# Layout of the convolution scratch, and the groups of block 0, in a bidirectional hybrid encoder layer

## The diff under test

The scratch of convolution results is laid out by chunk of 128 channels, position in the window and window, so that a store writes one long run for each partition; the load of a tile gathers eight runs of 256 bytes for each row and is cut where a window ends. The wait of `c_stats` counts the parts. In block 0 the numbers of groups in the eight `u` slots change from 0,2,2,2,2,2,3,3 to 0,2,3,3,2,3,1,2.

```diff
--- before.py
+++ after.py
@@ -86,7 +86,7 @@
     out_d = nc.dram_tensor("out", [S, D], F32, kind="ExternalOutput")
     hT_d = nc.dram_tensor("hT_scratch", [NB, 128, KD, TB], BF16)
     G_d = nc.dram_tensor("glu_scratch", [GROWS, D], BF16)
-    C_d = nc.dram_tensor("conv_scratch", [WIN * NW, D], BF16)
+    C_d = nc.dram_tensor("conv_scratch", [NB, WIN, NW, CCH], BF16)
     yb_d = nc.dram_tensor("yb_scratch", [NB, 2, 128, KD // 2, TB], BF16)
     R_d = nc.dram_tensor("taps_scratch", [128, RCOLS], BF16)
 
@@ -131,10 +131,16 @@
     def conv_slots(i):
 
         if i == 0:
-            return [0] * 4, [0] + [2] * 5 + [3] * 2
+            return [0] * 4, [0, 2, 3, 3, 2, 3, 1, 2]
         if i == NB - 1:
             return [0] * 4, [0] * 8
         return [3, 2 + (i < 5), 3, 2], [1] * 8
+
+    def C_parts(t):
+
+        r0 = NW * WIN - (t + 1) * 128
+        cuts = [r0] + [r for r in range(r0 + 1, r0 + 128) if r % WIN == 0] + [r0 + 128]
+        return list(zip(cuts, cuts[1:]))
 
     conv_at, k = {}, 0
     for i in range(NB):
@@ -464,7 +470,7 @@
 
             def store_C(ch):
                 sp.wait_ge(s_cev, GPC * (ch + 1))
-                sp.dma_start(out=bass.AP(C_d, (NW - 1) * WIN * D + ch * CCH, [[D, WIN], [-WIN * D, NW], [1, CCH]]),
+                sp.dma_start(out=bass.AP(C_d, ch * WIN * NW * CCH, [[NW * CCH, WIN], [CCH, NW], [1, CCH]]),
                              in_=Gw[0:WIN, ch % 2, :, :]).then_inc(st_C[ch % 2], 16)
 
             def load_wout(j):
@@ -479,7 +485,12 @@
                 if t >= 4:
                     sp.wait_ge(s_cn, t - 3)
                 r0 = NW * WIN - (t + 1) * 128
-                sp.dma_start(out=Ct[:, t % 4, :], in_=C_d.ap()[r0:r0 + 128, :]).then_inc(ld_C[t % 4], 16)
+                for a, b in C_parts(t):
+                    w, p = NW - 1 - a // WIN, a % WIN
+                    sp.dma_start(out=Ct[a - r0:b - r0, t % 4, :].rearrange("p (a b) -> p a b", b=CCH),
+                                 in_=bass.AP(C_d, (p * NW + w) * CCH,
+                                             [[NW * CCH, b - a], [WIN * NW * CCH, NB], [1, CCH]])
+                                 ).then_inc(ld_C[t % 4], 16)
 
             def load_yb(i):
                 for h in range(2):
@@ -1233,7 +1244,7 @@
 
             def c_stats(t):
                 sl = t % 2
-                ve.wait_ge(ld_C[t % 4], 16 * (t // 4 + 1))
+                ve.wait_ge(ld_C[t % 4], 16 * sum(len(C_parts(n)) for n in range(t % 4, t + 1, 4)))
                 for u in range(2):
                     ve.bn_stats(out=cst[:, sl, u, :], in_=Ct[:, t % 4, 512 * u:512 * u + 512]).then_inc(s_cbn, 1)
                 ve.wait_ge(s_cbn, 2 * (t + 1))
```

## The computation

```python
def conv_group(a, a_glu, a_gate, conv_w, conv_b, ln_g, ln_b):
    a = a * jax.nn.sigmoid(a_glu)
    a = lax.conv_general_dilated(            # depthwise, 31 taps, centred
        a, conv_w.astype(a.dtype), window_strides=(1,),
        padding=[(CONV_HALF, CONV_HALF)],
        dimension_numbers=("NWC", "WIO", "NWC"),
        feature_group_count=D_CONV) + conv_b
    a = jax.nn.silu(layer_norm(a, ln_g, ln_b))
    return a * jax.nn.silu(a_gate)

def gmlp_group(u, v, b_gate, ln_g, ln_b, w_s, b_s):
    v = layer_norm(v, ln_g, ln_b)            # 128-position chunks, 8 heads
    v = einsum("hpq,bnqhd->bnphd", w_s, v) + b_s
    return u * v * jax.nn.silu(b_gate)

h = rms_norm(x, norm_g) * (1.0 + scale) + shift        # scale, shift, gate from c
a, a_glu, a_gate, u, v, b_gate = split(h @ w_in)
y = concatenate([conv_group(...), gmlp_group(...)]) @ w_out
out = rms_norm(x + gate * y, final_g)
```

## The kernel as it stood

| | before |
| --- | --- |
| time, median of 3 runs | 1019.42 us (1018.83 to 1022.18) |
| the profiled execution's own time | 1020.67 us |
| its span (core 4, the slowest) | 1019.1 us |
| spans of the other cores | 1010.7 to 1018.3 us |
| mean granted TensorE clock, core 4; core 2 (1018.3 us); others | 0.990; 0.992; 0.993 to 0.996 |
| TensorE matmul busy | 969.0 us (95%) |
| VectorE busy, ScalarE busy | 551.0 us (54%), 419.0 us (41%) |
| packets moved, and those under 512 bytes | 128465, 82246 |
| chain that ended last, TensorE's share | 92% |

### Profiler output for the unedited kernel

How to read it: one execution, slowest core, us unless ns; L and a number is a source line. 1 busy time by engine, 2 the same in 40 slices (tenths; PEclk the granted TensorE clock), 3 DMA queues, 4 the chain that set the end, 5 groups by cost and what they waited for, 6 DMA issues and landing times.

```text
span 1019.1 us, 17989 instructions; the slowest of 8 cores (1010.7 to 1019.1 us)
## 1 busy us (share of the span) xinstructions
PE 969.0 (95%) x5837; PEld 481.8 (47%) x5944; DVE 551.0 (54%) x1052; ACT 419.0 (41%) x722; POOL 92.3 (9%) x157
## 2 busy tenths in 40 slices
PE   0699999999999999989999999999999999999997
PEld 0444444444445555545555554454444444444443
DVE  4653435445336766656666766674553735436243
ACT  2452443443326536444535442245244242442512
POOL 2000101101100000000001000010100101001000
PEclk9889999999999999999999999999999999999999
DMA  8995699898768899788959874464646345472342
GB/s 270 327 315 180 190 239 187 231 241 188 183 180 242 225 249 233 240 283 189 264 169 238 254 205 94 135 212 171 195 150 224 130 160 174 151 249 85 126 144 105
DMA packets 128465, 204.51 MB, mean 201 GB/s; under 512 B 82246, under 2 KB 90438, under 8 KB 121208
## 3 DMA queue, kind: packets, MB, share of 16 engines
q1 hardware_dynamic: 123624, 186.32, 60.9%
q0 software_dynamic: 2304, 8.39, 6.1%
q10 hardware_dynamic: 2448, 8.65, 2.3%
HBM read 160.99 MB, written 50.74 MB: 208 GB/s over the span
## 4 chain that ended last, share of the span: by engine, by line
PE 92%; DMA 3%; issue 1%; SPq 1%; DVE 1%; ACT 1%; POOL 0%; POOLq 0%; DVEq 0%; ACTq 0%
PE ps L778 32%; PE ps L829 22%; PE ps L743 20%; PE ps L879 9%; PE ps L770 2%; DMA sb_ada<-w_mod 2%; PE ps L724 2%; PE ps L805 1%; PE ps L787 1%; PE ps L711 1%; DMA sb_T<-taps_scratch 1%; SPq L445 1%; PE ps L758 1%; DVE sb_accq L1125 0%; ACT sb_hT L929 0%
## 5 line engine op out<-in xcount | busy, mean ns | idle before, releaser
L778 PE MATMUL ps<-sb_hT,sb_wb 128*128 128x512 bf16 x992 | 234.9, 381 | 2.7 <-ACT sb_vhat L1068 0.7
L743 PE MATMUL ps<-sb_wa,sb_hT 128*128 128x512 bf16 x937 | 207.9, 379 | 2.1 <-ACT sb_hT L929 0.9
L743 PEld LDWEIGHTS ps<-sb_wa,sb_hT 128*128 128x128 bf16 x960 | 93.2, 98 | 112.3 <-issue 3.0
L778 PEld LDWEIGHTS ps<-sb_hT,sb_wb 128*128 128x128 bf16 x1024 | 94.0, 98 | 97.1 <-issue 2.8
L829 PE MATMUL ps<-sb_wout,sb_ybt 128*128 128x512 bf16 (+1 forms) x516 | 120.6, 376 | 0.2
L829 PE MATMUL ps<-sb_wout,sb_sga 128*128 128x512 bf16 (+1 forms) x501 | 119.2, 376 | 1.0
L879 PE MATMUL ps<-sb_wb,sb_hT 128*128 128x512 bf16 x495 | 112.2, 379 | 1.9 <-DVE sb_ub L1362 1.0
L778 PE MATMUL ps<-sb_hT,sb_wg 128*128 128x512 bf16 x502 | 111.1, 379 | 0.5
L1200 DVE SCALAR_TENSOR_TENSOR sb_Gt<-sb_th,ps 128x512 bf16<-128x512 bf16 x64 | 43.7, 686 | 111.3 <-PE ps L743 107.5
L967 ACT ACTIVATE sb_Gp<-sb_Gw 128x336 bf16<-128x336 bf16 x128 | 94.2, 775 | 2.2 <-DMA sb_Gw<-glu_scratch 2.2
L1079 ACT ACTIVATE sb_sgb<-ps 128x512 bf16<-128x512 f32 x64 | 38.2, 597 | 136.2 <-PE ps L778 136.1
(11 more groups left out here) (88 smaller groups left out, 886.5 us busy)
## 6 DMA issues: line engine op xcount, KB each, us to landing
sb_T<-taps_scratch SPq DMA_DIRECT2D x32, 1024.0 KB, 10.6
sb_xt<-x SPq DMA_DIRECT2D x32, 512.0 KB, 9.8
sb_hT<-hT_scratch SPq DMA_DIRECT2D x16, 1024.0 KB, 10.4
sb_xres<-x SPq DMA_DIRECT2D x32, 512.0 KB, 4.6
out<-sb_xres SPq DMA_DIRECT2D x31, 512.0 KB, 2.9
sb_Gw<-glu_scratch SPq DMA_DIRECT2D x8, 1344.0 KB, 14.0
conv_scratch<-sb_Gw SPq DMA_DIRECT2D x8, 1029.0 KB
sb_ada<-w_first SPq DMA_DIRECT2D x16, 512.0 KB, 18.0
```

The costliest lines, as they stand in the source:

```text
L743: mm = pe.matmul(ps[:, b, :], lhsT=hT[:, (t // 4) % 2, j, (t % 4) * 128:(t % 4) * 128 + 128], rhs=wa[:, s, j, 512 * u:512 * u + 512], star ...
L778: mm = pe.matmul(ps[:, b, :], lhsT=w[:, j, c * 128:(c + 1) * 128], rhs=hT[:, n % 2, j, :], start=(j == 0), stop=(j == KD - 1))
```

## Forecast, written ahead of the run

TensorE was taken to bound the kernel nearly everywhere. Gains of 2.9 + 1.8 + 1.0 = 5.7 us on the slowest core, partly taken by the next, left about 4.7 off 1019.42: 1014.7 us, between 1010.5 and 1019.0.

## Timing with the edit

About level: a run takes 0.2% less time than it did.

The changed kernel takes 1017.83 us (median of 18 runs, 1016.14 to 1080.19), beside 1019.62 us for the kernel before on the same chips (18 runs). The ratio is 0.998, with a 95% interval of 0.9973 to 0.9988: a gain of about 0.2%, or 2 us. The forecast was a gain of 4.7 us. Medians here are over all executions, while a ratio leaves out those in which the cores of one half of the chip ran slow at a lower clock, such as the 1080.19.

A forecast was written before the change was run, and what follows sets the result against it.

The forecast's parts named there:

- The bound: TensorE bounds the kernel nearly everywhere; it loses 2.9 us to a taps load, 1.8 to the clock, 1.0 to `ub`.
- Tap loads behind them on the same queue should land sooner. I take the whole 2.9 + 1.8 us as gone.: Second phase, slowest core: stores in long runs let tap loads behind them land sooner, ending the 2.9 us wait and 1.8 us clock loss.
- The term: The 2.9 us taps wait in the second phase plus 1.8 us of lowered clock, claimed as wholly gone on the slowest core.
- The groups of block 0: End of block 0: one group with the second weight fold and two in the last slot end the 1.0 us `ub` wait.
- the taps term: Second phase, slowest core: the 2.9 us wait for shifted taps and 1.8 us of clock, both claimed as gone.
- The third phase: Tile loads become 1,024 pieces of 256 bytes, about 3 us against 5.4; loaded three to four tiles ahead, no wait expected.
- The way to a loss: Block 0's fourth taps load needed 12 us after issue instead of 16; if late, time stays at 1020 us.
- The other cores: Slowest core would end at 1013.4 us, others up to 1014.2, one at 1018.3 supposedly with the same wait; next takes part.

## Afterwards

### Why the prediction was wrong in size, and where

The prediction said that the time would fall by 4.7 us, from 1019.42 to 1014.7 us. It fell by about 2 us (ratio 0.998, 0.9973 to 0.9988). The direction was right; one term was given to the change that it does not remove. The main cause of the gain is the new numbers of groups in block 0: alone they gave a ratio of 0.9975 (0.9961 to 0.999), while the new layout alone gave 0.999 (0.998 to 1.0).

- **The bound.** It said that TensorE sets the time and that the waits left over are one of 2.9 us for a load of shifted taps at about 447 us, a dip of the clock behind it worth 1.8 us, and one of 1.0 us for VectorE's `ub`. This was right, sizes too. Sixteen matmuls behind the taps wait took 5.14 us before, 3.46 us where there was no dip: 1.68 us.
- **"Tap loads behind them on the same queue should land sooner. I take the whole 2.9 + 1.8 us as gone."** This is the step that failed. Tap loads did land sooner on the median, 9.3 us instead of 10.6. The one that TensorE waits for did not: 11.7 us instead of 11.4, issued at 436.4 us behind an `hT` load whose issue was held 7.6 us (7.4 before). What held that was a window load of 5,376 pieces of 256 bytes; no result store is issued between 407 us and that point. The cheaper stores did end a wait of 1.9 us that the window load had for the store of 408 us, through their common buffer, on four cores, but on core 4 the hold stayed as long. The wait became 3.4 us, and with the new layout alone it was 3.5 us, at a ratio of 0.999 (0.998 to 1.0). The mean share of the DMA engines, 0.89, had been read as if any traffic removed would relieve any load; the queue's order of issue would have shown that the transfers just in front were the `hT` load and the window load, and no store.
- **The term was real.** With the changed kernel's `hT` loads moved behind the four `v` tiles, the taps wait and the dip were gone on all cores and the time was 1013.34 us, ratio 0.9941 (0.9925 to 0.9957). With the window loads read from long runs instead, the order unchanged, the ratio was 0.994 (0.992 to 0.996) and the held issue took 0.32 us instead of 7.64. Against the change's 0.998, either is worth a further 4 us: the 2.9 + 1.8 us, nearly whole, lay where they were said to lie, but needed another change.
- **The groups of block 0.** It said that one group with the second weight fold and two in the last slot would end the `ub` wait, worth 1.0 us. Right: the wait of 0.8 to 1.0 us on every core is gone. But with the 4.7 us of the taps term not removed, 1.0 us is all that the forecast had left, and the change brought 1.2 to 2.8 us by its interval, these numbers alone 1.0 to 4.0. The mean core gained 1.3 us by the numbers alone, close to that wait, and the slowest core 2.8 us on average. Where that surplus comes from stays open, and that it made the forecast look less wrong is luck. The layout's share is between nothing and 0.2%.
- **The third phase.** It said that eight times as many pieces there would cost no wait of TensorE. Right for TensorE: from 670 to 960 us it is busy for 290.00 of 290 us on core 4. VectorE now waits 7.7 us in all for those tiles, three times, and none of it reaches TensorE. What it did not foresee is that SyncE's issues of these loads would be held, up to 12.0 us on core 4, where 1.4 was the most before.
- **The way to a loss.** Taps needed 4 us sooner in block 0 could be late. It happened on one core of eight, core 2, for about 0.6 us (3.8 us in two waits, the other 3.2), and didn't set the time. There the load was issued about 1.9 us later than on core 4, counted back from the end of the block, and landed in 10.9 us.
- **The other cores.** It took the slowest core to fall to the level of the next, about 1014 us. As the taps wait comes and goes by core, and the time is that of the slowest of eight, the slowest core changes from run to run. In the profiled execution after the change four cores waited 2.6 to 3.4 us, and two of them had the dip. Removing it from one would not have been enough; it has to go from all.

What remains open: the taps wait differs between cores (none to 3.4 us) as the hold (2.5 to 7.6 us) and the landing of the taps load (10.0 to 12.7 us) differ, but why these differ was not tried. Whether the reordered or the long-run loads would gain as much with the old stores was not tried either.

### What to carry to other kernels

Before a wait for a load is credited to a cheaper transfer, read the issuing queue's timeline backwards from that load: which issue in front of it is long, and which transfer stands before that one. Here only reordering around that transfer, or cutting it up less, moved the load; traffic taken away elsewhere lowered the DMA share and left the wait. And when the time is that of the slowest core, look at the wait on every core, since one core's profile does not show how often it comes.

### What the runs showed of the hardware

The issue of the 1 MB `hT` load on SyncE's queue took 0.32 us on all eight cores when the window load ahead of it read long runs, and 2.5 to 7.6 us when it came 5 to 7 us behind 5,376 pieces of 256 bytes; right behind a store of 4,116 such pieces it took 9.0 to 10.6 us, and 0.3 to 1.3 us behind the same store in long runs. The own issue of the transfer in small pieces is short (0.39 us); the next one pays, and all that is behind it. The Trainium skill, Perfetto Trace Analysis, section DMA Instruction — HWDGE, says that the profiled span of an issue runs from its semaphores being satisfied until its descriptors are generated and the sequencer is free for the next instruction, and leaves the data's movement out: the trace agrees, with a 1 MB load whose issue at 336.31 us shows 0.33 us and which lands 13.6 us after it. The Trainium skill, DMA: Bandwidth & Descriptors, section Issuing engines are not separate DMA queues, calls the sequencer's time to initiate a DMA usually small beside the DMA. For most issues here it is; the 7.64 us in front of a load that lands in 11.74 us is not, and that is what the kernel waits for.

The clock did not always fall after the same gap. After a wait of 2.9 us core 4 before was granted 0.66 from 450 to 455 us; after one of 3.4 us core 4 after the change kept 1.00.
